# Gathering the rows of the first expert pair: which operand of the 0/1 product is stationary

**Trace summary.** One profiled execution on the slowest core, in us unless ns is written; L12 is line 12 of the kernel. 1 busy time (PEld: TensorE's weight loads), 2 busy tenths in 40 slices (PEclk: granted clock), 3 DMA queues, 4 the chain that ended last, 5 costly groups with the idle time before them and its releaser, 6 DMA issues.

```text
span 1518.3 us, 14684 instructions
## 1 busy us (share of the span) xinstructions
PE 1288.2 (85%) x5936; PEld 649.5 (43%) x5936; DVE 362.3 (24%) x828; ACT 249.3 (16%) x442; POOL 83.0 (5%) x100
## 2 busy tenths in 40 slices
PE   6999989999999976777778879999978877888875
PEld 3678866644573322222232224874422322232222
DVE  2054477531441010110010005541100100010006
ACT  3233544332201000000000002420000000000002
POOL 1000000000000020000000000000100000000000
PEclk9999999999989988999999999889999999999998
DMA  9334556525169999999999998348999999999994
GB/s 349 86 88 155 180 152 213 139 85 236 69 272 413 427 403 416 426 429 425 428 426 426 424 428 352 144 161 364 427 427 428 426 427 427 428 426 426 426 420 182
DMA packets 73839, 492.95 MB, mean 325 GB/s; under 512 B 16797, under 2 KB 21565, under 8 KB 48694
## 3 DMA queue, kind: packets, MB, share of 16 engines
q1 hardware_dynamic: 57248, 449.35, 72.4%
q0 software_dynamic: 13536, 36.97, 7.3%
q10 hardware_dynamic: 3006, 5.97, 1.1%
HBM read 479.75 MB, written 36.56 MB: 340 GB/s over the span
## 4 chain that ended last, share of the span: by engine, by line
PE 52%; DMA 40%; DVE 3%; issue 2%; ACT 2%; SPq 0%; ACTq 0%; DVEq 0%
DMA ring<-in_moe_w 38%; PE ps L2179 19%; PE ps L1852 5%; PE ps L1859 5%; PE ps L2190 4%; PE ps L2111 3%; PE ps L2264 3%; PE ps L2168 1%; PE ps L2218 1%; DMA ring<-in_w_in 1%; PE ps L1901 1%; PE ps L2385 1%; PE ps L1882 1%; DVE arena L1321 1%; PE ps L2149 1%
## 5 line engine op out<-in xcount | busy, mean ns | idle before, releaser
L2179 PE MATMUL ps<-ring,arena 128*64 128x512 f32 x1920 | 465.9, 641 | 132.0 <-DMA ring<-in_moe_w 131.6
L2179 PEld LDWEIGHTS ps<-ring,arena 128*64 128x64 f32 x1920 | 149.1, 147 | 442.6 <-issue 265.3
L2190 PE MATMUL ps<-ring,arena 128*64 128x512 f32 x960 | 214.4, 598 | 30.2 <-issue 15.8
L1732 DVE TENSOR_TENSOR arena<-arena,ps 128x512 f32<-128x512 f32 x32 | 22.0, 688 | 788.6 <-ACT arena L1157 788.6
L2190 PEld LDWEIGHTS ps<-ring,arena 128*64 128x64 f32 x960 | 78.9, 138 | 144.9 <-issue 130.8
L1852 PE MATMUL ps<-arena,ring 128*128 128x260 f32 x512 | 121.4, 397 | 0.9 <-ACT arena L891 0.9
L1157 ACT ACTIVATE arena<-ps 128x512 f32<-128x512 f32 x32 | 19.1, 597 | 556.8 <-PE ps L2179 556.8
L1852 PEld LDWEIGHTS ps<-arena,ring 128*128 128x128 f32 x512 | 100.0, 198 | 18.8 <-issue 1.7
L1859 PE MATMUL ps<-ring,arena 128*128 128x512 f32 x192 | 87.8, 604 | 0.8 <-DMA ring<-in_w_in 0.8
L1163 ACT ACTIVATE arena<-ps,arena 128x1024 f32<-128x1024 f32 x32 | 35.6, 1113 | 317.6 <-PE ps L2190 317.6
L799 POOL DMA_INDIRECT arena<-hn_rows,arena x30 | 30.5, 1018 | 549.4 <-PE ps L2341 508.5
(11 more groups left out here) (302 smaller groups left out, 1030.1 us busy)
## 6 DMA issues: line engine op xcount, KB each, us to landing
ring<-in_moe_w SPq DMA_DIRECT2D x90, 4096.0 KB, 22.3
arena<-in_moe_w SPq DMA_DIRECT2D x12, 2048.0 KB, 18.5
ring<-in_w_in SPq DMA_DIRECT2D x7, 2048.0 KB, 19.7
y_rows<-c_zero POOLq DMA_DIRECT2D x2, 4160.0 KB, 17.9
ring<-y_rows SPq DMA_DIRECT2D x8, 1024.0 KB, 13.9
arena<-in_x_prompt SPq DMA_DIRECT2D x8, 512.0 KB, 6.6
ring<-in_w_out SPq DMA_DIRECT2D x2, 2048.0 KB, 12.7
hn_rows<-arena POOLq DMA_DIRECT2D x8, 512.0 KB, 6.2
```

Source lines behind the costliest of these rows:

```text
L2179: last = T.matmul(ps[r_, 2 + j, :], xgT[:, k, r_], w[:, k, :], start=(k == 0), stop=(k == KC - 1))
L2190: last = T.matmul(ps[r_, 5 + c, :], hactT[:, k, r_], w[:, k, c * 512:(c + 1) * 512], start=(k == 0), stop=(k == FC - 1))
```

**Timings so far.**

| What | Value |
|---|---|
| median of three runs | 1522.69 us |
| the profiled execution, its own time | 1520.08 us |
| its span, first to last instruction | 1518.3 us |
| mean granted TensorE clock | 0.95 of full speed |
| TensorE matmul busy | 1288.2 us (85%) |
| VectorE busy | 362.3 us (24%) |
| ScalarE busy | 249.3 us (16%) |
| HBM traffic over the span | 340 GB/s |
| share of the chain that ended last: TensorE, DMA | 52%, 40% |

**Reference program.**

```python
def hier_moe(h, wg_group, bg_group, wg_exp, bg_exp, w1, w3, w2):
    xt = h.reshape(n, d)
    glog = jnp.dot(xt, wg_group) + bg_group
    pg, gsel = lax.top_k(jax.nn.softmax(glog, -1), 1)              # 1 of 4 groups
    elog = (jnp.dot(xt, wg_exp) + bg_exp).reshape(n, 4, 8)         # 8 experts of the group
    elog = jnp.take_along_axis(elog, gsel[:, :, None], axis=1)[:, 0]
    pe, esel = lax.top_k(jax.nn.softmax(elog, -1), 2)
    gate = pe / jnp.sum(pe, -1, keepdims=True) * pg
    eid = gsel * 8 + esel
    return grouped_experts(xt, eid, gate, w1, w3, w2)
...
    # for every expert e, over the tokens xb that chose it:
    jnp.dot(jax.nn.silu(jnp.dot(xb, w1[e])) * jnp.dot(xb, w3[e]), w2[e])
```

**Patch.** In `rows_of_first` the 0/1 matrix of a tile becomes the stationary operand and the tile's rows move past it, 512 channels at a time: two matmuls for a tile in place of eight. The sum then has slots as partitions and channels as columns. After the fifth tile ScalarE copies one bank of it to SBUF and VectorE the other, VectorE between its operations for `member` of the fourth and the fifth tile. TensorE then turns the copy with eight transposes into two other banks (`turn_first`), from which `columns` reads. ScalarE's copy stands ahead of its exponential of the gates.

```diff
--- before.py
+++ after.py
@@ -234,7 +234,7 @@
         OVER_SLOT = (2, 3, 4)
         LAST_BANK = (2, 6, 4, 2, 6)
         RANK_BANK = (3, 3, 3, 5, 4)
-        ROWS_BANK = (6, 0)
+        ROWS_BANK, COLUMNS_BANK = (6, 0), (0, 6)
         FIRST_AT, MEMBER_AT = (1, 3, 5, 6, 7), (2, 4, 8, 9, 10)
         own = [at(13376, TILES, 2, CAP), at(12352, TILES, 2, CAP)]
         memT = at(14400, TOK)
@@ -274,6 +274,7 @@
         iota_below = at(19848, CAP)
         rank_below = at(19912, TILES, 2)
         first = at(26900, TILES, 2, CAP)
+        first_rows = at(14400, D)
         xslot = at(R + 1485, PAIRS).bitcast(U32)
         yslot = at(R + 1501, PAIRS).bitcast(U32)
         ohr = at(R + 1517, 2, NE)
@@ -468,6 +469,8 @@
 
         wt_in = [sem(f"wt_in{j}") for j in range(4)]
         w1_used = sem("w1_used")
+        rows_done = sem("rows_done")
+        rows_out = sem("rows_out")
         xg_in = sem("xg_in")
         x_turned = sem("x_turned")
         xT_ready = sem("xT_ready")
@@ -1149,6 +1152,8 @@
                             turned_rows(u - 1)
                         if 0 <= u - 2 < TILES:
                             scaled_rows(u - 2)
+                act.wait_ge(rows_done, l + 1)
+                nc.scalar.activation(first_rows[:, 0:512], ps[:, ROWS_BANK[l], :], ACT.Copy).then_inc(rows_out, 1)
                 act.wait_ge(mem_ready, TILES * (l + 1))
                 nc.scalar.activation(dexp, dexp, ACT.Exp).then_inc(gexp_ready, 1)
 
@@ -1629,7 +1634,7 @@
                     if not at_first:
 
                         dve.wait_ge(h_done, PAIRS * l + i)
-                    b = ROWS_BANK[l] if at_first else 0
+                    b = COLUMNS_BANK[l] if at_first else 0
                     V.tensor_tensor(xgT, ps[:, b:b + 2, :].rearrange("p a (k c) -> p (a k) c", k=4),
                                     wide(gain_of_rows[:, l, :], [P, KC, 2 * CAP], 2), ALU.mult).then_inc(xT_ready, 1)
 
@@ -1689,8 +1694,11 @@
                             route(u - 2)
 
                 first_members(TILES - 1)
-                for p in range(2, TILES):
-                    members(p)
+                members(2)
+                members(3)
+                dve.wait_ge(rows_done, l + 1)
+                V.tensor_copy(first_rows[:, 512:D], ps[:, ROWS_BANK[l] + 1, :]).then_inc(rows_out, 1)
+                members(4)
 
                 columns(0, True)
                 dve.wait_ge(slots_summed, l + 1)
@@ -2260,12 +2268,18 @@
                             pe.wait_ge(mixT_ready, 2 * TILES)
                     pe.wait_ge(hn_ready, TILES * l + p + 1)
                     pe.wait_ge(member_ready, 2 * TILES * l + FIRST_AT[p])
+                    for c in range(2):
+                        last = T.matmul(ps[:, ROWS_BANK[l] + c, :], first[0:n, t].rearrange("p a c -> p (a c)"),
+                                        hall[0:n, t, c * 512:(c + 1) * 512], start=(p == 0), stop=(p == TILES - 1))
+                    if p == TILES - 1:
+                        last.then_inc(rows_done, 1)
+
+                def turn_first():
+
+                    pe.wait_ge(rows_out, 2 * l + 2)
                     for k in range(KC):
-                        last = T.matmul(ps[:, ROWS_BANK[l] + k // 4, (k % 4) * P:(k % 4 + 1) * P], hall[0:n, t, k:D:KC],
-                                        first[0:n, t].rearrange("p a c -> p (a c)"), start=(p == 0 and k % 4 == 0),
-                                        stop=(p == TILES - 1), skip_group_check=True)
-                    if p == TILES - 1:
-                        last.then_inc(x_turned, 1)
+                        last = T.transpose(ps[:, COLUMNS_BANK[l] + k // 4, (k % 4) * P:(k % 4 + 1) * P], first_rows[:, k:D:KC], ident)
+                    last.then_inc(x_turned, 1)
 
                 def gate_sums():
 
@@ -2331,6 +2345,7 @@
                 ranks(TILES - 1)
                 rows_of_first(3)
                 rows_of_first(4)
+                turn_first()
                 for p in range(2, TILES):
                     slot_sums(p)
```

**After the run.** Run time went down by 0.78%.

The changed kernel takes 1513.34 us (median of 14 runs, 1502.88 to 1517.94), against 1523.41 us for the kernel before (14 runs, 1518.87 to 1530.78). The ratio is 0.9922 with a 95% interval of 0.9898 to 0.9945, so the change saves 11.9 us (8.4 to 15.5 us; the ratio's distance from 1, times 1523.41 us). The ratio is estimated from all the runs; the two medians by themselves lie 10.1 us apart. The profiled execution took 1514.61 us, with a span of 1512.8 us.

What follows compares the result with a forecast made beforehand. It took the gather of pair 0, with its strided weight loads, to lie on the path: savings of 9.1 and 8.6 us, 17.7 together, less about 2.5 for the clock, give 1522.7 - 15.2 = 1507.5 us, range 1502.5 to 1514.

Steps and rivals of the forecast that it cites:

- The mechanism: Gather of pair 0, both layers: 20 records of 512 columns replace 80, and the time saved moves the weight stream and end.
- the term for the lower clock: Both layers' gathers: about 2.5 us taken off the saving in all, for part of each stretch at the half level.
- the gather lies on the path: Between routing and first expert products, waits run through pair 0's gather: 19.44 us in layer 0, 19.7 us in layer 1.
- the weight stream passes on what it gives back: After the gather: the stream stands still until first products free a slot, so it and the end move by as much.
- the old records didn't feel the clock: Old gather, layer 0: records hardly felt the clock's fall to 0.71, staying at 0.24 us, bound by strided weight loads.
- Twenty records of 0.43 us, 8.6 us in a layer: New gather sum: ten matmuls, 20 records of 512 columns a layer, saving 10.8 us in layer 0, 11.1 in layer 1.
- Copy, turn and handovers, 1.7 us in a layer: Added at the sum's end: copy 0.70 us, eight transposes about 0.87 us, two more handovers 0.1 us together.
- A wait of 0.8 us for the last tile's routing in layer 1: Layer 1's gather: VectorE's routing of the last tile can't come forward as far as the sum, costing an estimated 0.8 us.

**Why the prediction was nearly right, and where its sum missed.**

Forecast were 1507.5 us, 15.2 us less than before, with a range of 1502.5 to 1514 us; measured were 1513.34 us, near the upper end of that range, and a saving of 11.9 us. The mechanism held; the term for the lower clock was too small, 2.5 us for what cost 4.2 us.

The main cause of the measured outcome is the strided weight load of the old gather. Its stationary side took every eighth channel of a tile's rows, a load of 128 such columns took 335 ns, and 80 loads and matmuls followed one another every 0.24 us, 19.4 us in layer 0 and 19.7 us in layer 1. With neighbouring channels on the stationary side of the same kernel, nothing swapped and 80 loads in a layer as before, a load took 192 ns, a record 0.115 us at the whole clock, and the kernel 14.3 us less (9.9 to 18.9 us), with the channels of the first pair left out of step with its weights' rows. The change does away with the same load in another way: the 0/1 matrix, which is contiguous, is loaded 20 times in a layer, and 512 channels move past it each time. The gather's records then took 10.65 and 10.73 us, and the kernel 11.9 us less (8.4 to 15.5 us).

The Trainium skill, in "SBUF — State Buffer", section "Door 1: The DMA port swizzle", says that accesses to SBUF need two hits in a 16-byte line for full bandwidth, and that each access which goes to a new line pays. A step of eight float32 puts every element on a line of its own, and the trace agrees with the direction: 335 ns against 192 ns. The Trainium skill, in "TensorE: Matmul & The Clock Gate", section "LDWEIGHTS (loading the stationary operand)", puts a load at about the number of columns over 1.2, in ns, whence an estimate of 107 ns for 128 columns. Both loads of this case, of float32, stand above that estimate, at 192 and 335 ns, and the measurement decides.

Point by point:

- That the gather lies on the path, and that the weight stream passes on what it gives back: right. With the change in layer 0 alone the kernel took 5.8 us less (2.1 to 9.6 us) for a stretch that is 7.5 us shorter, with some 488 us of expert work behind it. That all of it reaches the end, as was forecast, lies within that interval and is not shown more closely. The load of weights that the first products release was issued at 441.02 us in place of 447.99 us in the kernel before.
- That the old records didn't feel the clock, as they were bound by their strided loads: right, and the basis of the whole saving. A strided record took 3.99 / 16 = 0.25 us at a clock of 0.61 and, with layer 0 changed alone, 3.88 / 16 = 0.24 us in the same place at a clock of 1.00; with neighbouring channels it followed the clock, from 0.115 us at 1.00 to 0.19 us at 0.58.
- Twenty records of 0.43 us, 8.6 us in a layer: right at the whole clock (3.53 / 8 = 0.44 us), but a part ran at the lower level, and the sum took 10.65 and 10.73 us. This is the step that failed: for the clock 2.5 us were taken off in all, and the sums alone cost 2.05 + 2.13 = 4.2 us more than 8.6 us each. 512 moving columns felt the clock in full: eight records took 5.21 us at a clock of 0.67, 0.65 us each, against 0.44 us at 1.00.
- Copy, turn and handovers, 1.7 us in a layer: they took 1.93 us in layer 0 and 2.65 us in layer 1. The eight transposes were put at 0.87 us, from transposes of neighbouring channels; these take every eighth channel, and until their result could be used they took 1.16 us in layer 0, at the whole clock, and 1.88 us in layer 1, for the most part at the lower level (clock 0.57 over that stretch).
- A wait of 0.8 us for the last tile's routing in layer 1: the profile after has none, since the two tiles summed ahead of it took 5.21 us at a clock of 0.67, and the routing was done by then. With layer 1 changed alone the same eight records took about 3.7 us, at the whole clock, and a wait of 0.71 us stood there. The wait and the low clock are two prices for one stretch, and the forecast had counted both.
- Not counted: the ranks of the last tile in layer 0, which ran at a clock of 0.50 before and of 1.00 after, went from 1.42 us to 0.78 us.

Together the stretches give 13.95 us where 15.2 us were forecast. The terms miss by more than that, in both directions: the clock and the turn cost about 2.9 us more, the absent wait and the faster ranks gave back about 1.4 us, and the remaining 0.2 us lies between them. That the misses partly cancel is luck: neither the absent wait nor the faster ranks was forecast. Between 13.95 us and the measured 11.9 us these runs show no difference, as the interval reaches from 8.4 to 15.5 us. The two profiled executions differ by 5.5 us only, mostly because the mixer of layer 1 took 69.95 us, at a clock near 0.7 in its later part, against 64.87 us before. That doesn't take the change: with layer 1 changed alone, and all ahead of that mixer as before, it took 69.75 us as well. The mean clocks point the same way: the profiled execution before, at 0.950, is near the top of the 0.935 to 0.953 (median 0.941) of 26 others of the same kernel, and the one after, at 0.938, is the lowest of its 14 (0.938 to 0.949).

**What to carry to other kernels.**

Before swapping a matmul's operands, look at the step of the stationary one: where the weight load's records are long and the spacing of the records doesn't follow the clock, the load may be the limit. Here it was, and either a contiguous stationary operand or fewer, wider matmuls removed it. Price the replacement at both levels of the clock, since a form bound by moving columns gets all of the clock's swing that the old form hid, and don't count the low clock and a wait for another engine twice where the one hides the other. When single profiles are compared, cut them into stages first: here one untouched stage moved by 5 us and hid nearly half of the gain.

**What the runs showed of the hardware that was not expected.**

- A float32 weight load of 128 columns took 335 ns with a step of eight elements and 192 ns with neighbouring ones. The strided one took 335 ns at a clock of 1.00 too (16 records with layer 0 changed alone); the contiguous one took 190 ns at 1.00 and 333 ns at 0.58. So near the lower level the two loads are about equally long, and the stride cost most at the whole clock. For the strided ones the spacing was 0.24 to 0.25 us a record at a clock of 0.61 as at one of 1.00; the contiguous ones moved from 0.115 us at the whole clock to 0.19 us (3.02 us for 16) at 0.58.
- The step did not cost every load as much: in transposes the weight loads took 188 ns at the whole clock where the turned data had a step of eight (the new turn of layer 0), and 141 ns where it had neighbouring channels.
- The granted clock of one untouched stage differs between executions: a stretch of layer 1's mixer between the transposes of two tiles ran at 1.00 in the profile before and at 0.68 in the one after, and took 11.1 and 16.0 us. What decides this these runs don't show.
